# Another table of turns for the expert rows of a hybrid decoder step, and other rows given to the matrix engine

## Chip, cores and metric

One core of one Trainium2 chip. The metric is the time of one launch in microseconds on the device, lower is better. Engines are named as in the profile: PE multiplies matrices, DVE is the vector engine, ACT the scalar engine, POOL issues the expert gathers, SP issues most of the loads. All data is float32.

## What is computed

One decoder layer on 1024 prompt tokens (8 tiles of 128) and 8 sample tokens with a paged cache of 4096 positions each. Two token mixers (latent attention with 8 heads, retention with 4 heads) run side by side and are merged by gates; then each token asks a mixture of single-row experts:

```
q_abs, q_pe, ckv, krope, rq, rk, rv, rg, ga, gb = mixer_projections(xn, pos, w_in, ...)
o_lat = mla_prompt(q_abs, q_pe, ckv, krope)
o_ret, st_p = retention_prompt(rq, rk, rv, log_gamma)
hp = hp + merge_branches(o_lat, o_ret, rg, ga, gb, w_uv, ret_norm_g, w_oa, w_ob, w_out)
hp = hp + peer(rms_norm(hp, ffn_norm_g), peer_w_q, peer_sub_keys, peer_u, peer_v)
...
eid = jnp.take_along_axis(cid, top_pos, axis=-1)
act = jax.nn.gelu(jnp.einsum('thkd,td->thk', expert_u[eid], tb))
return jnp.einsum('thk,thkd->td', g * act, expert_v[eid])
```

Eight heads choose 16 of the 16384 experts each, so each token reads 128 rows of `peer_u` and 128 rows of `peer_v`, 4 KB each, from a table in device memory. The outputs are the normalised prompt and sample tokens, the new cache entries and the new retention states.

## The kernel before

The prompt tiles are taken in five units, `UNITS = [(0,), (1, 2), (3, 4), (5, 6), (7,)]`; in a unit of two tiles every weight loaded serves both. Every engine runs the same list of stages, written as generators that yield a stage's name at each step: for each tile of the unit `lat`, `uq`, `reto`, `squares`, `normed`, `keys`, sixteen times `head` (two for each attention head) and `ov`; then for the whole unit the weight stages `rg`, `oa`, `gate`, `ob`, `gate`, `merge`, `out`, `x2`, `wq`, one yield for each 512 KB part of a weight; then `pqT` and `top` (on DVE the choice of the best keys, L2156 to L2190, and the norm of the next tile), `xT`, and `linA`, the first projection of the next unit's two tiles, 24 yields, beside which DVE chooses the experts of the unit's tokens (`dve_chosen`, L2200). The sample's part follows (`pe_last` and the like), and then a tail.

The experts of a tile are worked off one unit later, beside the front work. Step s of 1044 takes u row s and v row s - 20 (LAG). A row here is one indirect DMA on POOL (L820): 128 partitions x 4 KB, 512 KB, into one of nine slots (`RING`); POOL issues u and v rows alternately and waits until the slot's last user is done (L524). A u row is dotted with the tokens on DVE (L2507). A v row is weighted and summed: on DVE into `xr` (L2535), or on PE as two 128x512 matmuls with a diagonal matrix that ACT makes (L2629, L1351). Each matmul of 512 columns is two records in the trace, so a v row on PE is four. Which of the two takes a v row is decided before the program is written, by the stage beside which its step stands (L504).

What sets the order is a table. `beside` (L843) takes one yield of the front work and then as many turns of the experts as the deal gives, and the same deal holds on PE, ACT and DVE; a turn is two steps, so two u and two v rows.

```
deals = [dealt(names, UNIT_TURNS[u], lambda i, n: BESIDE[n]) for u, names in enumerate(unit_names)]
...
stage = turn_stage[min((n + LAG) // 2, len(turn_stage) - 1)]
on_pe.append(stage in ALL_ON_PE or (stage in MOST_ON_PE and n % 3 > 0) or (stage in HALF_ON_PE and n % 2 == 1))
```

`UNIT_TURNS = (0, 64, 128, 128, 72)` (L2708) fixes how many turns a unit has; `dealt` (L481) spreads them over its yields in proportion to the weights in `BESIDE` (L2709). The sample's part has 130 turns by another table, `SAMPLE_SHARES`. POOL's own order (all gathers in turn, L814) and SP's order (all loads, L651) do not depend on the table; they run ahead as far as slots come free: nine for the rows, four for the weights (`WSLOTS`).

## Time and profile before

| | us |
|---|---|
| median of 2 runs (4255.74 to 4264.73) | 4260.23 |
| the profiled execution, its own time | 4264.73 |
| its span, first to last instruction | 4262.9 |
| PE busy in the span | 3208.6 (75%) |
| DVE busy | 2772.8 (65%) |
| POOL busy | 2390.3 (56%) |
| ACT busy | 715.5 (17%) |
| moved by DMA | 1425.11 MB, mean 334 GB/s |

The profiled execution is 2 us longer than its span and 4.5 us over the median. DMA share is the mean busy share of the core's 16 DMA engines. "issue" is time in which an engine waited for nothing that the profile shows.

### The profile page before, as it was taken

How to read it: one execution, taken by the hardware profiler on the slowest of the kernel's cores; microseconds unless marked ns; L12 is line 12 of the kernel's file. 1: busy time of each engine (PE TensorE's matmuls, PEld its weight loads, DVE VectorE, ACT ScalarE, POOL GpSimd, SP SyncE). 2: the span in 40 equal slices, each digit the busy share in tenths (PEclk: the TensorE clock that was granted, in tenths of full speed). 3: DMA queues.
4: the chain of work that ended last, by engine and by line, in shares of the span. 5: the costliest groups of instructions: out<-in, count | busy, mean ns of one | idle time of the engine just before them, and what ended most of it. 6: DMA issues, size and time to landing. Idle time of an engine off the chain costs nothing. (4 is left out here: it accounts for less than half of the span.)

```text
span 4262.9 us, 38318 instructions
## 1 busy us (share of the span) xinstructions
PE 3208.6 (75%) x10949; PEld 1586.9 (37%) x10949; DVE 2772.8 (65%) x6278; ACT 715.5 (17%) x2175; POOL 2390.3 (56%) x2069
## 2 busy tenths in 40 slices
PE   7887788897677988896868987986676678878213
PEld 4344443443233434343433343343232345555112
DVE  2156644776666767777677668866578556676676
ACT  2112210212121112111211112121011021111001
POOL 0004643336767665557776666576567556565664
PEclk8997899998786999997889999988999799899556
DMA  5766987779999998889999998999999999999996
GB/s 176 231 204 232 341 313 264 266 261 338 358 370 354 398 383 332 323 317 360 366 382 369 400 373 321 332 354 365 399 363 351 343 334 371 359 364 363 401 402 240
DMA packets 541605, 1425.11 MB, mean 334 GB/s; under 512 B 88234, under 2 KB 147251, under 8 KB 541395
## 3 DMA queue, kind: packets, MB, share of 16 engines
q0 software_dynamic: 297216, 1082.26, 67.7%
q1 hardware_dynamic: 197666, 314.45, 21.1%
q10 hardware_dynamic: 46514, 25.96, 2.1%
q8 instruction: 89, 1.46, 0.1%
q14 instruction: 120, 0.98, 0.1%
HBM read 1404.99 MB, written 17.47 MB: 334 GB/s over the span
## 5 line engine op out<-in xcount | busy, mean ns | idle before, releaser
L820 POOL DMA_INDIRECT rows<-in_peer_v_dram,pe_id x1024 | 1222.1, 1193 | 890.8 <-DVE dots L2507 599.3
L820 POOL DMA_INDIRECT rows<-in_peer_u_dram,pe_id x1024 | 1149.0, 1122 | 933.7 <-DVE pe_id L2255 294.4
L1351 PE MATMUL PS<-rows,diags 128*128 128x512 f32 x2264 | 1265.3, 698 | 468.8 <-DMA rows<-in_peer_v_dram,pe_id 405.1
L2507 DVE CUSTOM_DVE_ANT_0 rows<-rows,px 128x1024 f32<-128x1024 f32 x1024 | 1236.5, 1221 | 404.9 <-DMA rows<-in_peer_u_dram,pe_id 354.8
L1351 PEld LDWEIGHTS PS<-rows,diags 128*128 128x128 f32 x2264 | 459.6, 218 | 1082.5 <-issue 1024.2
L2535 DVE SCALAR_TENSOR_TENSOR xr<-rows,gcoef,xr 128x1024 f32<-128x1024 f32 x458 | 588.6, 1285 | 117.1 <-issue 92.7
L884 PE MATMUL PS<-wbuf,xt 128*128 128x512 f32 x800 | 406.4, 614 | 53.0 <-DMA wbuf<-in_w_in_dram 29.9
L884 PE MATMUL PS<-wbuf,z 128*128 128x512 f32 x752 | 388.0, 600 | 6.5 <-DMA wbuf<-in_w_oa_dram 4.6
L2629 ACT ACTIVATE diags<-ident,gcoef 128x128 f32<-128x128 f32 x566 | 200.7, 395 | 310.4 <-issue 141.3
L884 PEld LDWEIGHTS PS<-wbuf,xt 128*128 128x128 f32 x800 | 148.0, 195 | 245.0 <-issue 159.7
L941 PE MATMUL PS<-wbuf,xt 128*128 128x512 f32 (+1 forms) x480 | 223.5, 563 | 13.8 <-ACT xt L1451 6.9
L884 PE MATMUL PS<-wbuf,wide 128*128 128x512 f32 (+1 forms) x416 | 202.6, 601 | 32.6 <-ACT z L1451 10.4
L884 PEld LDWEIGHTS PS<-wbuf,z 128*128 128x128 f32 x752 | 144.3, 192 | 191.9 <-issue 178.0
L864 PE MATMUL PS<-ident,WK 128*128 128x128 f32 x548 | 98.1, 326 | 144.0 <-issue 45.6
L864 PEld LDWEIGHTS PS<-ident,WK 128*128 128x128 f32 x548 | 82.8, 172 | 206.9 <-issue 104.4
L949 PE MATMUL PS<-wbuf,KV 128*128 128x512 f32 (+1 forms) x288 | 134.8, 550 | 0.0
L884 PEld LDWEIGHTS PS<-wbuf,wide 128*128 128x128 f32 x416 | 80.4, 199 | 131.8 <-issue 92.0
L941 PEld LDWEIGHTS PS<-wbuf,xt 128*128 128x128 f32 x480 | 88.1, 194 | 110.4 <-issue 88.3
L1045 PE MATMUL PS<-KV,WK 128*128 128x64 f32 x576 | 90.1, 308 | 44.1 <-issue 23.4
L1574 ACT ACTIVATE WK<-PS 128x512 f32<-128x512 f32 (+3 forms) x96 | 44.1, 489 | 437.9 <-PE PS L864 252.1
L1024 PE MATMUL PS<-KV,qt 96*128 96x512 f32 (+3 forms) x192 | 88.6, 576 | 23.8 <-DVE mx L2032 12.9
L1045 PEld LDWEIGHTS PS<-KV,WK 128*128 128x128 f32 x576 | 80.4, 217 | 63.0 <-issue 36.3
(417 smaller groups left out, 2869.9 us busy)
## 6 DMA issues: line engine op xcount, KB each, us to landing
wbuf<-in_w_in_dram SPq DMA_DIRECT2D x226, 512.0 KB
wbuf<-in_peer_w_q_dram SPq DMA_DIRECT2D x88, 512.0 KB
wbuf<-in_w_out_dram SPq DMA_DIRECT2D x44, 512.0 KB
wbuf<-in_w_ob_dram SPq DMA_DIRECT2D x42, 512.0 KB
KV<-in_cache_ckv_dram SPq DMA_DIRECT2D x144, 128.0 KB
rows<-in_peer_u_dram,pe_id POOLq DMA_INDIRECT x1028, 4.1
rows<-in_peer_v_dram,pe_id POOLq DMA_INDIRECT x1024
wbuf<-in_w_oa_dram SPq DMA_DIRECT2D x24, 512.0 KB
```

The costliest lines, as they stand in the source:

```text
L820: pool.indirect_dma_start(row_slot(kind, n), None, a["peer_u" if kind == "u" else "peer_v"][0], bass.IndirectOffsetOnAxis(ap=pe_id[t % 3][ ...
L864: last = nc.tensor.transpose(b[0:m, k * n:(k + 1) * n], src, ident[0:n, 0:n])
L884: last = nc.tensor.matmul(b[:, 0:wd], lhs[x][:, (k0 + j) * P:(k0 + j + 1) * P], block_w[:, j * wd:(j + 1) * wd], start=(k0 + j == 0), stop ...
L941: last = nc.tensor.matmul(A.bank(t, "linA", i)[:, 0:wd], xt[:, (k0 + j) * P:(k0 + j + 1) * P], block_w[:, j * wd:(j + 1) * wd], start=(fir ...
L949: last = nc.tensor.matmul(other[:, 0:wd], next_lhs(t, k0 + j), block_w[:, j * wd:(j + 1) * wd], start=(first_k and j == 0), stop=(last_k a ...
L1024: last = nc.tensor.matmul(DJ.bank(t, "score", h)[:, i:i + w], qt[0:HD, h * P:(h + 1) * P], key_t[0:HD, h, i:i + w], start=True, stop=True)
L1045: last = nc.tensor.matmul(bank[6][:, h * VH:(h + 1) * VH], pt[:, k * P:(k + 1) * P], value[:, k, h * VH:(h + 1) * VH], start=(k == 0), sto ...
L1351: last = nc.tensor.matmul(bank[3 + 4 * c], diag(n), row_slot("v", n)[:, c * 512:(c + 1) * 512], start=start, stop=stop)
L1574: lambda b: nc.scalar.activation(pt[:, i * 512:i * 512 + w], b[:, 0:w], ACT.Copy))
L2507: V.tensor_tensor_reduce(out=row, in0=row, in1=px[:, :], scale=1.0, scalar=0.0, op0=ALU.mult, op1=ALU.add, accum_out=dots[:, at_:at_ + 1]) ...
L2535: V.scalar_tensor_tensor(out=y[:, :], in0=row_slot("v", n), scalar=gcoef[:, g % 2 * TOPK + k:g % 2 * TOPK + k + 1], in1=y[:, :], op0=ALU.m ...
L2629: nc.scalar.activation(diag(n), ident[:, :], ACT.Copy, scale=gcoef[:, g % 2 * TOPK + k:g % 2 * TOPK + k + 1]).then_inc(diag_ready.sem, 1)
```

## The change

Three constants at the end of the file change; no instruction's form does.

```diff
-BESIDE = {"lat": 1.0, "uq": 0.8, "reto": 1.2, "squares": 1.2, "normed": 1.2, "keys": 1.2, "head": 1.5, "ov": 1.0, "rg": 0.45, "oa": 0.45,
+BESIDE = {"lat": 1.5, "uq": 1.0, "reto": 1.5, "squares": 1.5, "normed": 1.5, "keys": 1.5, "head": 2.0, "ov": 1.5, "rg": 0.25, "oa": 0.25,
...
-ALL_ON_PE = ("lat", "uq", "reto", "squares", "normed", "keys", "ov", "merge", "x2", "pqT", "top", "xT", "linA")
-MOST_ON_PE = ("page",)
-HALF_ON_PE = ("ret", "head")
+ALL_ON_PE = ("lat", "uq", "reto", "squares", "normed", "keys", "ov", "merge", "x2", "pqT", "top", "xT")
+MOST_ON_PE = ("head", "page")
+HALF_ON_PE = ("ret",)
```

The rest of the table: gate and ob 0.45 to 0.25, merge 2.5 to 2.0, out 0.5 to 0.25, x2 2.5 to 2.0, wq 0.45 to 0.3, pqT 2.0 to 1.0, top 1.5 to 1.0, xT stays 1.0, linA 0.45 to 0.4. Worked out by the program's own rule, the turns of each unit fall on the stages like this (before, after):

| stages | unit 1 | unit 2, and unit 3 | unit 4 |
|---|---|---|---|
| lat to ov, all tiles | 35, 45 | 70, 90 | 28, 40 |
| of these head | 24, 32 | 50, 64 | 20, 28 |
| rg | 2, 1 | 3, 2 | 3, 2 |
| oa, gate, ob, gate, merge, out | 10, 5 | 20, 11 | 15, 9 |
| x2 | 2, 2 | 5, 4 | 2, 2 |
| wq | 4, 3 | 8, 4 | 6, 4 |
| pqT, top, xT | 5, 3 | 11, 7 | 9, 7 |
| linA | 6, 5 | 11, 10 | 9, 8 |
| in all | 64, 64 | 128, 128 | 72, 72 |

Of the 1024 v rows 566 are summed on PE before and 602 after. A v row beside a head goes to PE two times in three where it was one in two; beside linA it goes to DVE where it went to PE.

PE in the heads of tile 7: the score matmuls of one head (L1024), the transposes of its probabilities (L864), its values (L1045), and v rows (L1351, two matmuls each). Before:

```order
L1024 MATMUL PS<-KV,qt 128x512 x2
L1351 MATMUL PS<-rows,diags 128x512 x2
L864 MATMUL PS<-ident,WK 128x128 x8
L1045 MATMUL PS<-KV,WK 128x64 x8
L1351 MATMUL PS<-rows,diags 128x512 x2
L1024 MATMUL PS<-KV,qt 128x512 x2
L1351 MATMUL PS<-rows,diags 128x512 x2
L864 MATMUL PS<-ident,WK 128x128 x8
L1045 MATMUL PS<-KV,WK 128x64 x8
L1351 MATMUL PS<-rows,diags 128x512 x4
```

After:

```order
L1024 MATMUL PS<-KV,qt 128x512 x2
L1351 MATMUL PS<-rows,diags 128x512 x2
L864 MATMUL PS<-ident,WK 128x128 x8
L1045 MATMUL PS<-KV,WK 128x64 x8
L1351 MATMUL PS<-rows,diags 128x512 x6
L1024 MATMUL PS<-KV,qt 128x512 x2
L1351 MATMUL PS<-rows,diags 128x512 x4
L864 MATMUL PS<-ident,WK 128x128 x8
L1045 MATMUL PS<-KV,WK 128x64 x8
L1351 MATMUL PS<-rows,diags 128x512 x6
```

In these rows two or three v rows stood between the scores of two heads, and now there are four or five.

PE at the beginning of linA in unit 2, behind the transposes of the two next tiles (L864, L922); L941 and L949 multiply the same weight with the one and the other tile. Before:

```order
L1351 MATMUL PS<-rows,diags 128x512 x16
L864 MATMUL PS<-ident,WK 128x128 x8
L922 MATMUL PS<-ident,KV 128x128 x8
L941 MATMUL PS<-wbuf,xt 128x512
L949 MATMUL PS<-wbuf,KV 128x512
L941 MATMUL PS<-wbuf,xt 128x512
L949 MATMUL PS<-wbuf,KV 128x512
L1351 MATMUL PS<-rows,diags 128x512 x4
```

After:

```order
L1351 MATMUL PS<-rows,diags 128x512 x12
L864 MATMUL PS<-ident,WK 128x128 x8
L922 MATMUL PS<-ident,KV 128x128 x8
L941 MATMUL PS<-wbuf,xt 128x512
L949 MATMUL PS<-wbuf,KV 128x512
L941 MATMUL PS<-wbuf,xt 128x512
L949 MATMUL PS<-wbuf,KV 128x512
```

The v rows beside linA are gone from PE; before, two came at every second or third part of the weight, to the end of the stage.

DVE in the out stage of unit 2: the residual sums of the two halves (L2137), and dots (L2507) and v rows (L2535) between them; L2147 is the norm that follows. Before:

```order
L2137 TENSOR_TENSOR xr<-PS,xr 128x512
L2137 TENSOR_TENSOR WK<-PS,WK 128x512
L2507 ISA rows,dots<-rows,px 128x1024
L2507 ISA dots 128x1
L2535 SCALAR_TENSOR_TENSOR xr<-rows,gcoef,xr 128x1024
L2507 ISA rows,dots<-rows,px 128x1024
L2507 ISA dots 128x1
L2535 SCALAR_TENSOR_TENSOR xr<-rows,gcoef,xr 128x1024
L2137 TENSOR_TENSOR xr<-PS,xr 128x512
L2137 TENSOR_TENSOR WK<-PS,WK 128x512
L2507 ISA rows,dots<-rows,px 128x1024
L2507 ISA dots 128x1
```

After:

```order
L2535 SCALAR_TENSOR_TENSOR xr<-rows,gcoef,xr 128x1024
L2507 ISA rows,dots<-rows,px 128x1024
L2507 ISA dots 128x1
L2535 SCALAR_TENSOR_TENSOR xr<-rows,gcoef,xr 128x1024
L2137 TENSOR_TENSOR xr<-PS,xr 128x512
L2137 TENSOR_TENSOR WK<-PS,WK 128x512
L2137 TENSOR_TENSOR xr<-PS,xr 128x512
L2137 TENSOR_TENSOR WK<-PS,WK 128x512
L2147 ISA WK,stat<-xr 128x1024
L2147 ISA stat 128x1
```

The two halves of the residual stand together now, with no expert rows between them and the norm.

## Rows read from the trace of the kernel before

**Rows 1.** The page, 40 slices of the span (each 107 us), busy tenths and GB/s.
```profile
PE   7887788897677988896868987986676678878213
DMA  5766987779999998889999998999999999999996
GB/s 176 231 204 232 341 313 264 266 261 338 358 370 354 398 383 332 323 317 360 366 382 369 400 373 321 332 354 365 399 363 351 343 334 371 359 364 363 401 402 240
```

**Rows 2.** Timeline of SP: start, length and count of one run of weight loads.
```profile
1557.08 96.78 SPq L633 DMA_DIRECT2D wbuf<-in_peer_w_q_dram  x16
```

**Rows 3.** Windows, units 1 to 4 behind the heads: PE, PEld, DVE, ACT, POOL, PEclk, DMA.
```profile
587.00:728.00 141.00, 133.49 (x329) 59.91 (x327) 52.89 (x76) 18.58 (x46) 42.25 (x36) 0.99 0.82 287
728.00:814.00 86.00, 73.75 (x227) 37.45 (x228) 56.19 (x181) 19.70 (x74) 31.31 (x26) 0.94 0.75 263
814.00:858.00 44.00, 26.40 (x89) 12.92 (x88) 41.11 (x199) 13.81 (x51) 21.15 (x18) 0.89 0.70 239
858.00:954.00 96.00, 95.84 (x240) 44.48 (x239) 73.37 (x240) 9.51 (x25) 30.64 (x28) 0.98 0.77 261
1412.00:1567.00 155.00, 144.30 (x345) 64.48 (x344) 108.43 (x161) 20.30 (x51) 99.74 (x80) 0.97 1.03 401
1567.00:1670.00 103.00, 89.01 (x251) 42.97 (x251) 70.28 (x194) 20.73 (x77) 55.14 (x45) 0.93 0.93 350
1670.00:1745.00 75.00, 51.10 (x130) 21.39 (x130) 64.89 (x246) 17.01 (x60) 50.04 (x44) 0.91 0.86 309
1745.00:1864.00 119.00, 115.24 (x287) 53.09 (x285) 85.28 (x263) 14.43 (x43) 61.48 (x52) 0.99 0.87 304
2317.00:2473.00 156.00, 143.49 (x344) 61.41 (x342) 108.47 (x161) 20.05 (x51) 101.59 (x80) 0.99 1.03 400
2473.00:2572.00 99.00, 86.70 (x253) 42.46 (x253) 70.41 (x194) 20.73 (x77) 57.21 (x45) 0.95 0.97 364
2572.00:2645.00 73.00, 49.57 (x127) 20.23 (x125) 64.43 (x245) 15.07 (x52) 47.91 (x42) 0.91 0.85 309
2645.00:2754.00 109.00, 104.09 (x577) 38.60 (x576) 85.89 (x266) 19.62 (x68) 63.04 (x55) 0.98 0.94 337
2959.00:3156.00 197.00, 130.83 (x301) 53.43 (x300) 124.92 (x233) 22.29 (x68) 115.82 (x92) 0.93 1.03 400
3156.00:3330.00 174.00, 118.84 (x326) 49.51 (x326) 131.05 (x377) 30.58 (x96) 119.05 (x99) 0.88 0.91 331
```

**Rows 4.** Windows, first to eighth head of tiles 3, 4, 5, 6 and 7.
```profile
1016.00:1143.00 127.00, 79.39 (x182) 34.80 (x182) 94.18 (x163) 19.53 (x52) 93.32 (x83) 0.78 0.95 351
1228.00:1361.00 133.00, 89.60 (x221) 43.70 (x221) 89.59 (x147) 18.84 (x53) 90.18 (x87) 0.73 0.97 367
1926.00:2055.00 129.00, 84.30 (x239) 41.55 (x240) 95.72 (x161) 22.93 (x58) 95.55 (x86) 0.78 0.96 357
2135.00:2265.00 130.00, 83.35 (x263) 41.87 (x263) 91.65 (x147) 21.93 (x53) 92.10 (x89) 0.87 0.98 375
2806.00:2904.00 98.00, 76.16 (x261) 41.41 (x262) 79.40 (x139) 21.76 (x47) 72.05 (x65) 0.84 0.95 349
```

**Rows 5.** Groups by line on POOL in 1016:1143: busy us, mean ns, idle before.
```profile
L820 POOL DMA_INDIRECT rows<-in_peer_u_dram,pe_id x42 | 47.4, 1128 | 16.9 <-issue 12.7 <-remote 3.4 <-PE PS L1351 0.8
L820 POOL DMA_INDIRECT rows<-in_peer_v_dram,pe_id x41 | 46.9, 1143 | 17.1 <-issue 11.9 <-DVE dots L2507 5.2
```

**Rows 6.** Groups by line on DVE and PE in 1016:1143.
```profile
L2507 DVE CUSTOM_DVE_ANT_0 rows<-rows,px 128x1024 f32<-128x1024 f32 x44 | 53.7, 1225 | 28.5 <-DMA rows<-in_peer_u_dram,pe_id 28.4
L2535 DVE SCALAR_TENSOR_TENSOR xr<-rows,gcoef,xr 128x1024 f32<-128x1024 f32 x22 | 28.2, 1284 | 3.3 <-issue 1.9
...
L1351 PE MATMUL PS<-rows,diags 128*128 128x512 f32 x84 | 60.4, 863 | 34.2 <-DMA rows<-in_peer_v_dram,pe_id 25.7 <-issue 5.2 <-DVE fin L2552 3.3
```

**Rows 7.** Groups by line on PE in 1745:1864 (linA of unit 2).
```profile
L1351 PE MATMUL PS<-rows,diags 128*128 128x512 f32 x95 | 44.6, 612 | 3.8 <-DMA rows<-in_peer_v_dram,pe_id 3.8
```

**Rows 8.** Waits in 1016:1143: engine, line, releaser, us in total, times, longest.
```profile
ACT WK L1574 <- PE PS L864: 40.1, 4, 11.3
```

2 lines of the change are left out of this document (1 added, 1 removed).

## The prediction

> **What bounds the kernel now.** I read the page's slices first [rows 1]: the DMA engines are busy 8 tenths and more from the tenth slice to the last but one, while PE moves between 6 and 9 and falls away at the end. The time is therefore a matter of how steadily the expert gathers flow beside the rest, and I cut the span into stages (the windows view). The bounds come from the timeline: SP issues loads four parts ahead of PE, so wq of unit 2, whose first load goes out at 1557, begins at about 1567 [rows 2]; the heads are cut where DVE reads the first and the eighth head's scores.
>
> The unit of the argument is the turn: two steps of the experts, so two rows of u and two of v, four indirect DMAs of 128 x 4 KB, 2.1 MB. At the 401 GB/s of 1412:1567 [rows 3] that is 5.2 us of DMA.
>
> In the attention heads, tiles 3 to 7 [rows 4], the gathers set the pace. The stretch from the first head's maximum to the eighth's is seven heads, 14 yields, 21.9 turns in a pair unit: 127, 133, 129 and 130 us. DMA is at 0.95 to 0.98 and PE at about 65%, DVE at about 72%. POOL, which issues the gathers, is full: in 1016:1143 it is busy 93.3 us over 83 gathers, plus 24.6 us of "issue" between them, 118 of 127 us [rows 4, 5]. That is 1.42 us a gather, 5.7 us a turn. Tile 7 agrees: its score reads and transposes are the longest of all, it has 17.5 turns, and it needs 98 us, 5.6 a turn.
>
> In the weight stages of a pair unit (rg to wq, each loaded weight serves two tiles) the matrix engine is full. In unit 1, 587:728, PE is busy 133.5 of 141 us with few gathers beside it; in unit 2 the same stage takes 155 us with 80 gathers, PE 144.3, DMA 1.03 [rows 3]. PE and DMA are both nearly full there: the gathers ride almost free under the matmuls. In unit 4 (one tile) PE is at 131 of 197 us and DMA at 1.03: there a gather costs its full DMA time.
>
> After wq comes a DVE stage (lists, norms: 1670:1745, DVE 65 of 75 us, and in unit 1 41 of 44), then linA, where PE is full again (115 of 119 us) and DVE is at 85 [rows 3].
>
> **The change part by part.** Nothing is added or taken out of the work: 2048 gathers, 1024 dots and all matmuls of the weights stay. Turns move inside a unit: +10 into the tile stages (lat to ov) of unit 1, +20 in units 2 and 3 each, +12 in unit 4, 62 in all, and as many leave the stages behind them. The turns of the sample's part are unchanged. Of the v rows 36 more go to PE (566 to 602), more in the heads, none in linA.
>
> Turns into the tile stages: 62 x 5.7 = +353 us. Below this lies 5.2 (DMA alone at 401 GB/s), above it 6.1 (127 us / 83 gathers x 4), so +322 to +378. PE and DVE have room: 28 turns in seven heads are 56 v rows; two thirds of them on PE are 37, at 2.9 us each (60.4 us over 84 records, four to a v row, at that stretch's clock of 0.78 [rows 6]) 107 us, and 19 us of attention beside them (79.4 - 60.4), in 160; DVE has 56 dots x 1.23 + 19 v rows x 1.28 and some 12 of its own (94.2 - 53.7 - 28.2), 105 of 160 [rows 4, 6].
>
> Turns out of the other stages, per unit. Unit 1 (10 turns): rg one turn, which lies in the gather-paced stretch, -5; oa to out five turns less, but PE is full, 0; wq one turn, 0; lists two turns, -5 (four dots); linA see below, -8. Sum -18.
> Unit 2 (20 turns): rg -5. Out of oa to out go nine turns, which would be 47 us of DMA, but the stage ends on the 141 us of unit 1: 155 - 141 = -14. Out of x2 and wq go five: 103 us down to some 88 (unit 1 needs 86 with two turns less), -15. Lists, pqT and top lose four: unit 1 needs 44 us with five turns, unit 2 75 with eleven, so 5.2 a turn, -21. linA -5. Sum -60.
> Unit 3: -5, 156 to 141 -15, 99 to 88 -11, 73 to 54 -19, linA +5. Sum -45.
> Unit 4 (12 turns): rg -5; eight turns out of 2959:3156, DMA-bound, at 5.2, -42; three behind it in 3156:3330 at 5.7, -17 (POOL 119 us busy over 99 gathers plus 0.3 each, 149 of 174). Sum -64.
>
> linA: in 1745:1864 the v rows on PE take 44.6 us over 95 records [rows 7], 1.9 a row. 22 rows leave: PE 115 - 41 = 74 us. DVE has 85.3, of which 22 dots of 1.23 are 27; after the change 20 dots and 20 v rows of 1.28 are 50, so 58 + 50 = 108. DVE reaches some 95% at best in the list stage of unit 1 (41.1 of 44), so 114 us: the stage changes its master from PE to DVE and keeps its length, 119 to 114 in unit 2 and 109 to 114 in unit 3. Unit 1: 12 dots go (-14.8) and 10 with their v rows come (+25.1), 73.4 to 84 us, so 88 us instead of 96. If DVE stood idle as long as before (34 us) it would be 142; if DVE hid everything, PE's 74 us would be left. I take 114, next to DVE's own busy sum.
>
> Sum: +353 - 18 - 60 - 45 - 64 = +166 us. On the profiled execution's 4264.7 us that is 4431; the median of the runs shown lies 4.5 us below it, so 4426, rounded to 4425.
>
> One rule speaks for a different price of a turn. The windows show 400 and 401 GB/s over 155, 156 and 197 us [rows 3], and 351 to 375 in the heads. The Trainium skill, "DMA: Bandwidth & Descriptors", section "Where 436 GB/s comes from", puts the limit of transfers between HBM and SBUF at about 358 GB/s per core. By that rule a turn would cost 5.9 us everywhere and the heads would stand at the limit of the memory itself. The trace disagrees, since this core draws 401 for long stretches; the sum goes by POOL's 5.7.
>
> **The rivals.**
> Rival 1, faster: the heads are paced by attention's own chain (scores, maximum, exponent, transpose, values), and the gathers only fill what is left, so that further turns there cost little. The place is the heads of units 1 to 4, the price per turn decides: below 187 / 62 = 3.0 us the change is not slower, below 1.6 it is faster by over 2%. At nothing it gives 4426 - 353 = 4073. For it: ACT waits 40 us of 127 for PE's transposes [rows 8], and POOL has 8 to 17 us of waits in these stretches. Against it: with 0.3 us of issue a gather POOL is 87 to 94% full in them, and tile 7, with more attention and fewer turns, takes the same time per turn.
> Rival 2, linA comes free: DVE fits its 20 v rows into its idle time, and linA shrinks to some 77, 70 and 75 us in units 2, 3 and 1, which is 37 + 44 + 13 = 94 us less: 4331. For it: PE is at 1.00 of linA and DVE at 0.72. Against it: DVE is in order, its list steps are serial, and its busy sum alone is 108.
> Rival 3, lighter DVE, faster POOL: a gather on POOL takes 1.12 us on the mean here and 1.25 in 1412:1567, so part of it is a wait inside the instruction. If that wait came from DVE's work on two SBUF operands, v rows moved to PE would take it away, and with 1.0 us a gather a turn in the heads would fall to DMA's 5.2 us; over the 265 turns that the tile stages then hold this is -133: 4293. Against it: the 1.25 stand where DMA is at 1.03 and DVE (0.70) is no busier than in the heads (0.74), so the wait goes with DMA [rows 3, 4].
> The rule beside rival 3 is of the Trainium skill, "SBUF — State Buffer", section "Who interferes with whom": a VectorE instruction with two SBUF inputs contends with a GpSimd instruction that reads SBUF. Both the dot and the v row have two such inputs, so it would price every moved row; by the rows of the two windows I see no such price.
>
> **How the numbers follow.** A measurement of this kernel can tell some 2% from no change, 85 us: faster means under 4175, slower over 4345. Forecast 0.73, rival 1 0.07, rival 2 0.11, rival 3 0.09. Forecast alone: from head turns at 5.2 (-31) with linA half free (-47) to head turns at 6.1 (+25) and linA 20 us longer in three units (+60, of the 28 that 142 us would mean), 4345 to 4510. Rivals 2 and 3 draw the low end to 4305, the high end is cut to 4500. Faster 0.07, within 2% 0.20, slower 0.73.
>
> **What would show it.** Right: the stretch from the first to the eighth head of tiles 3 to 6 takes some 160 us instead of 130, with POOL over 90% full in it; the oa to out stage of units 2 and 3 ends at 141 us with DMA near 300 GB/s instead of 400; linA is about as long as before, with DVE at 0.9 and above and PE under 0.75; the GB/s row has deeper holes behind each unit's heads. Wrong: head stretches under 145 us (rival 1, or 3 if POOL's mean falls to 1.0), or linA under 90 us (rival 2). It would also be wrong if the weight stages got shorter than 141 us, since I hold them to be PE's.

## The result and the profile after

The changed kernel takes 4509.11 us (median of 2 runs, 4503.61 to 4514.61) against 4260.23: 1.0584 of before, 95% interval 1.0511 to 1.0658. Its profiled execution took 4466.19 us (span 4464.4), 1% less than the two timed ones; executions of the changed kernel lay between 4466 and 4515 in all, so single executions of it are read to 1% here.

The page's slices (40 of 112 us), which answer to [rows 1]:

```profile
PE   7886889887686898866776988677773667778313
DMA  5758986679999987989999977889998999999996
GB/s 172 242 187 307 357 289 220 237 256 375 363 379 363 358 283 274 330 294 349 365 371 356 334 270 278 323 320 350 371 350 303 327 346 345 369 364 350 393 398 256
```

The windows of the first to the eighth head of tiles 3 to 7, which answer to [rows 4]; the columns are the length, busy us of PE, PEld, DVE, ACT and POOL, the granted clock, DMA share and GB/s:

```profile
1042.00:1198.00 156.00, 105.24 (x243) 46.39 (x244) 98.39 (x165) 24.74 (x68) 120.33 (x107) 0.84 0.97 365
1304.00:1468.00 164.00, 111.32 (x282) 49.75 (x282) 105.39 (x188) 24.75 (x73) 120.90 (x109) 0.86 0.98 369
2011.00:2173.00 162.00, 113.32 (x304) 54.06 (x303) 101.27 (x167) 27.83 (x74) 122.05 (x110) 0.86 0.95 354
2282.00:2445.00 163.00, 114.67 (x324) 53.89 (x323) 107.80 (x188) 26.73 (x69) 120.16 (x107) 0.90 0.97 365
2980.00:3131.00 151.00, 108.92 (x330) 54.00 (x330) 98.51 (x172) 27.24 (x65) 106.14 (x97) 0.88 0.93 343
```

156, 164, 162, 163 and 151 us, where it was 127, 133, 129, 130 and 98. POOL is busy 120.3 us over 107 gathers in the first; the lines of that window, which answer to [rows 5, 6], give it another 16.2 and 15.9 us of issue, 152 of 156 us (0.98); with the issue time it is 0.93 to 0.95 in tiles 4 to 6:

```profile
L1351 PE MATMUL PS<-rows,diags 128*128 128x512 f32 x145 | 87.4, 744 | 40.0 <-DMA rows<-in_peer_v_dram,pe_id 39.7
L2507 DVE CUSTOM_DVE_ANT_0 rows<-rows,px 128x1024 f32<-128x1024 f32 x56 | 68.5, 1225 | 51.6 <-DMA rows<-in_peer_u_dram,pe_id 51.5
L820 POOL DMA_INDIRECT rows<-in_peer_v_dram,pe_id x54 | 64.2, 1189 | 16.8 <-issue 16.2 <-DVE dots L2507 0.6
L820 POOL DMA_INDIRECT rows<-in_peer_u_dram,pe_id x53 | 56.6, 1068 | 16.8 <-issue 15.9 <-PE PS L1351 0.9
```

The windows behind the heads, which answer to [rows 3]: oa to out of unit 1; oa to out, x2 and wq, lists, linA of unit 2; oa to out of unit 3; oa to wq of unit 4; and everything behind it:

```profile
620.00:761.00 141.00, 133.66 (x330) 60.09 (x328) 33.94 (x51) 18.59 (x46) 23.63 (x20) 0.99 0.69 230
1531.00:1676.00 145.00, 137.89 (x336) 62.80 (x335) 55.14 (x79) 19.38 (x48) 46.19 (x40) 0.98 0.83 293
1676.00:1776.00 100.00, 83.92 (x244) 41.55 (x244) 61.24 (x189) 21.01 (x78) 41.95 (x36) 0.91 0.78 277
1776.00:1826.00 50.00, 33.20 (x103) 15.32 (x102) 47.12 (x208) 14.25 (x52) 25.76 (x22) 0.93 0.75 258
1826.00:1937.00 111.00, 76.60 (x194) 35.35 (x192) 107.46 (x288) 7.28 (x18) 56.12 (x47) 0.85 0.86 313
2509.00:2656.00 147.00, 139.68 (x338) 63.56 (x336) 55.27 (x80) 19.39 (x48) 45.66 (x40) 0.97 0.83 291
3184.00:3356.00 172.00, 126.67 (x302) 54.03 (x300) 82.56 (x166) 22.08 (x67) 70.47 (x59) 0.93 0.95 352
3356.00:4464.00 1108.00, 633.75 (x3790) 377.78 (x3789) 763.86 (x1470) 139.81 (x489) 689.63 (x569) 0.77 0.95 345
```

Cut at the same loads as before, the two profiled executions differ like this (us; "foreseen" is the prediction's own terms for these rows):

| stage | before | after | sum of differences | foreseen |
|---|---|---|---|---|
| lat to ov and rg, units 1 to 4 | 248, 458, 453, 205 | 285, 563, 573, 267 | +323 | +333 |
| oa to out, units 1 to 3 | 140, 155, 156 | 141, 145, 146 | -20 | -29 |
| x2, wq, units 1 to 3 | 86, 103, 99 | 81, 100, 99 | -7 | -26 |
| oa to wq, unit 4 | 197 | 172 | -25 | -42 |
| lists, linA, units 1 to 3 | 140, 194, 182 | 126, 161, 163 | -66 | -53 |
| behind unit 4's wq | 1107 | 1108 | +1 | -17 |

The rest of the span, unit 0, is 4 us shorter. The loss stands where it was foreseen and has nearly the foreseen size; what came back elsewhere is 118 us instead of 167. The other signs came as foreseen: the GB/s row has deeper holes behind each unit's heads (220 and 274 GB/s where it was 261 and 317), and oa to out of units 2 and 3 runs at 293 and 291 GB/s.

### The profile page after: what moved, and what is told of

Its sections match the earlier page's. It is cut to its first block, busy times and chain, and to the rows that moved or that the text cites. A ratio compares the mean times of both kernels' runs of the same rounds, so it can differ in the third digit from the quotient of the medians.

```text
span 4464.4 us, 38637 instructions
## 1 busy us (share of the span) xinstructions
PE 3261.3 (73%) x11093; PEld 1612.4 (36%) x11093; DVE 2729.5 (61%) x6242; ACT 725.0 (16%) x2211; POOL 2390.5 (54%) x2069
## 4 chain that ended last, share of the span: by engine, by line
PE 32%; POOL 20%; DVE 17%; issue 15%; DMA 11%; another core or an unknown queue 2%; ACT 2%; SPq 0%; ACTq 0%; DVEq 0%; POOLq 0%
POOL rows L820 20%; PE PS L884 18%; DMA rows<-in_peer_v_dram,pe_id 6%; PE PS L1351 6%; DVE rows L2507 3%; DVE xr L2535 3%; PE PS L941 2%; PE PS L864 1%; DMA out_ret_s_dram<-KV 1%; DMA rows<-in_peer_u_dram,pe_id 1%; DVE WK L2248 1%; DMA wbuf<-in_w_in_dram 1%; PE PS L1268 1%; DVE WK L2251 1%
## 5 line engine op out<-in xcount | busy, mean ns | idle before, releaser
L820 POOL DMA_INDIRECT rows<-in_peer_v_dram,pe_id x1024 | 1242.3, 1213 | 1182.9 <-DVE dots L2507 899.0
L1351 PE MATMUL PS<-rows,diags 128*128 128x512 f32 x2408 | 1320.7, 688 | 472.3 <-DMA rows<-in_peer_v_dram,pe_id 414.9
L2507 DVE CUSTOM_DVE_ANT_0 rows<-rows,px 128x1024 f32<-128x1024 f32 x1024 | 1239.2, 1221 | 573.2 <-DMA rows<-in_peer_u_dram,pe_id 528.8
L820 POOL DMA_INDIRECT rows<-in_peer_u_dram,pe_id x1024 | 1129.5, 1103 | 837.3 <-DVE pe_id L2255 290.8
L1351 PEld LDWEIGHTS PS<-rows,diags 128*128 128x128 f32 x2408 | 487.1, 217 | 1130.4 <-issue 1104.2
L2535 DVE SCALAR_TENSOR_TENSOR xr<-rows,gcoef,xr 128x1024 f32<-128x1024 f32 x422 | 542.8, 1286 | 89.0 <-issue 72.0
L2629 ACT ACTIVATE diags<-ident,gcoef 128x128 f32<-128x128 f32 x602 | 209.7, 393 | 296.6 <-DVE gcoef L2524 143.4
L941 PE MATMUL PS<-wbuf,xt 128*128 128x512 f32 (+1 forms) x480 | 226.3, 569 | 22.3 <-DMA wbuf<-in_w_in_dram 9.8
L864 PE MATMUL PS<-ident,WK 128*128 128x128 f32 x548 | 92.6, 313 | 145.0 <-DVE WK L2296 46.6
L864 PE MATMUL PS<-ident,z 128*128 128x128 f32 x133 | 24.5, 323 | 181.8 <-DVE z L1954 176.2
L864 PEld LDWEIGHTS PS<-ident,WK 128*128 128x128 f32 x548 | 78.6, 165 | 199.7 <-issue 51.5
L949 PE MATMUL PS<-wbuf,KV 128*128 128x512 f32 (+1 forms) x288 | 135.1, 551 | 0.0
L941 PEld LDWEIGHTS PS<-wbuf,xt 128*128 128x128 f32 x480 | 86.5, 194 | 117.2 <-issue 79.1
L1024 PE MATMUL PS<-KV,qt 96*128 96x512 f32 (+3 forms) x192 | 89.6, 582 | 44.2 <-DVE mx L2032 32.5
L1045 PE MATMUL PS<-KV,WK 128*128 128x64 f32 x576 | 85.1, 296 | 47.5 <-issue 28.7
```

The costliest lines, as they stand in the source:

```text
L820: pool.indirect_dma_start(row_slot(kind, n), None, a["peer_u" if kind == "u" else "peer_v"][0], bass.IndirectOffsetOnAxis(ap=pe_id[t % 3][ ...
L864: last = nc.tensor.transpose(b[0:m, k * n:(k + 1) * n], src, ident[0:n, 0:n])
L941: last = nc.tensor.matmul(A.bank(t, "linA", i)[:, 0:wd], xt[:, (k0 + j) * P:(k0 + j + 1) * P], block_w[:, j * wd:(j + 1) * wd], start=(fir ...
L949: last = nc.tensor.matmul(other[:, 0:wd], next_lhs(t, k0 + j), block_w[:, j * wd:(j + 1) * wd], start=(first_k and j == 0), stop=(last_k a ...
L1024: last = nc.tensor.matmul(DJ.bank(t, "score", h)[:, i:i + w], qt[0:HD, h * P:(h + 1) * P], key_t[0:HD, h, i:i + w], start=True, stop=True)
L1045: last = nc.tensor.matmul(bank[6][:, h * VH:(h + 1) * VH], pt[:, k * P:(k + 1) * P], value[:, k, h * VH:(h + 1) * VH], start=(k == 0), sto ...
```

## The experiments

All run on the chip with the kernel before beside them. Where a result has an interval, both kernels were timed several times in turn; the others are one execution each.

**One part of the change alone.** First the table of turns without the sets:

```diff
-BESIDE = {"lat": 1.0, "uq": 0.8, "reto": 1.2, "squares": 1.2, "normed": 1.2, "keys": 1.2, "head": 1.5, "ov": 1.0, "rg": 0.45, "oa": 0.45,
+BESIDE = {"lat": 1.5, "uq": 1.0, "reto": 1.5, "squares": 1.5, "normed": 1.5, "keys": 1.5, "head": 2.0, "ov": 1.5, "rg": 0.25, "oa": 0.25,
...
```

> The new weights of the turns (62 turns more in the tile stages) with the old sets (linA all on PE, a head's v rows one in two). My theory: the turns are the loss, the sets only change which engine sets the length of linA. Head stretches of tiles 3 to 6 some 160 us as in the changed kernel, linA from its first to its last matmul about 113 us instead of 75, but the next unit begins with it; time within 20 us of the changed kernel. Rival (the sets are the loss, v rows on DVE beside linA and the sample's lists): back towards the kernel before, under 4350.

4477.49 us, 1.048 (1.0421 to 1.0539). The head stretches of tiles 3 to 6 are 158, 160, 169 and 163 us, and the weight's own matmuls of linA in unit 2 take 112, as expected. Then the sets without the table:

```diff
-ALL_ON_PE = ("lat", "uq", "reto", "squares", "normed", "keys", "ov", "merge", "x2", "pqT", "top", "xT", "linA")
-MOST_ON_PE = ("page",)
-HALF_ON_PE = ("ret", "head")
+ALL_ON_PE = ("lat", "uq", "reto", "squares", "normed", "keys", "ov", "merge", "x2", "pqT", "top", "xT")
+MOST_ON_PE = ("head", "page")
+HALF_ON_PE = ("ret",)
```

> The old weights with the new sets (linA's v rows on DVE, a head's two in three on PE). My theory: head stretches 126 to 133 us as before; linA's matmuls end after 75 us, the stage is held by DVE to 112 to 118; in all +10 to +40 over the kernel before, 4270 to 4300. Rival (the sets are the loss): +150 or more.

4301.69 us, 1.0076 (1.0049 to 1.0102); the head stretches are 127, 135, 132 and 139 us, the last a little over the expected 133. And the changed kernel once more beside the two:

> The changed kernel itself, unchanged, to read the others against it on one chip and to see how far its executions lie apart (4466, 4504 and 4515 so far). If the spread belongs to the kernel, its runs scatter by 1% again and the median lies near 4500; if the first chip was at fault, they agree within 0.3%, near 4465.

4497.78 us, 1.0543 (1.0483 to 1.0603). The parts add up (4.8 and 0.8 against 5.4%): the moved turns are the loss, the sets add a little, and the time with the table alone is 20 us under the changed kernel beside it. More than half of what the sets lose in the profiled execution (31 of 54 us) shows in one window, from the end of unit 4's wq to the end of the execution, 1137 us in the run with the sets alone, where before and after it was 1107 and 1108. Its first 140 us are the lists and linA of the sample. The same stretch of before, then both windows of the run with the sets alone:

```profile
3156.00:3296.00 140.00, 95.16 (x254) 37.94 (x253) 111.82 (x335) 28.35 (x87) 103.99 (x87) 0.93 0.92 333
```

```profile
3180.00:3320.00 140.00, 44.97 (x103) 18.91 (x104) 118.13 (x317) 18.14 (x56) 91.23 (x74) 0.67 0.82 291
3180.00:4317.00 1137.00, 637.58 (x3805) 379.96 (x3805) 771.83 (x1474) 141.59 (x494) 705.75 (x579) 0.77 0.94 342
```

DVE is busy 118 of 140 us and PE 45, where it was 112 and 95: v rows that PE had time for were given to a DVE that had little. In the changed kernel, with three turns fewer in this stage, the same sets cost nothing that shows (1108 us, and 1118 in its repeated execution).

**linA between the two engines.** On the kernel before:

```diff
-ALL_ON_PE = ("lat", "uq", "reto", "squares", "normed", "keys", "ov", "merge", "x2", "pqT", "top", "xT", "linA")
+ALL_ON_PE = ("lat", "uq", "reto", "squares", "normed", "keys", "ov", "merge", "x2", "pqT", "top", "xT")
...
-HALF_ON_PE = ("ret", "head")
+HALF_ON_PE = ("ret", "head", "linA")
```

> The kernel before with one edit: beside linA every second v row on DVE instead of none. linA's master was PE at 99 to 111 us in units 2 and 3 and becomes DVE at 112 to 118 when all v rows move; with half of them both need some 95 to 100. My theory: linA 98 us, 5 to 13 us less in each of three units, 4230 to 4255. Rival (DVE's serial choice of experts sets the stage whatever it gets): as before or up to 20 us slower.

4268.17 us, 1.0003 (0.9974 to 1.0032): the expected 4230 to 4255 us did not come. In the window of linA of unit 2, PE and DVE are at 0.86 and 0.87 where PE was at 0.97 and DVE at 0.72 [rows 3]:

```profile
1720.00:1838.00 118.00, 101.34 (x268) 47.73 (x268) 103.25 (x291) 14.91 (x45) 68.45 (x56) 0.96 0.92 337
```

From the first to the last of the weight's own matmuls it is 92 us instead of 111, but lists and linA together are only 10 and 9 us shorter in units 1 and 2 and 4 longer in unit 3, and behind unit 4's wq, where the sample's own linA stands, 17 us are lost, as with the sets alone.

**Who paces the heads: bytes?** Each gather brings 2 KB a partition instead of 4 (left out: half of each row, and so half of the experts' sums; the same row numbers are used on the table seen as rows of 2 KB, so the pieces may also be other ones than the chosen experts', with the same number of bytes), on the kernel before and on the changed one:

```diff
+            nc.gpsimd.memset(rows[:, :], 0.0).then_inc(zeroed, 1)
+            pool.wait_ge(zeroed, 2)
...
-                pool.indirect_dma_start(row_slot(kind, n), None, a["peer_u" if kind == "u" else "peer_v"][0],
+                pool.indirect_dma_start(row_slot(kind, n)[:, 0:D // 2], None,
+                                        a["peer_u" if kind == "u" else "peer_v"][0].rearrange("e (a d) -> (e a) d", a=2),
```

> The kernel before with gathers of half the bytes: 2 KB for each of the 128 partitions (the other half of each slot is zero, so the experts' sums are left out by half); instructions on all engines as before. What paces the heads? My theory, POOL's issue: 82 gathers in the seven-head stretch of tile 3 at some 1.24 us each (0.94 busy and 0.3) give 102 to 115 us, not less, against 126. Rival A, the DMA engines: half the bytes let the stretch fall to whatever attention needs, the same length in e5 and e6. Rival B, attention's chain: it stays at 120 to 126.

> The changed kernel with the same half gathers (half of the experts' sums left out). My theory, POOL's issue: 107 gathers at 1.24 give 132 to 145 us for the stretch, against 156 to 160 with whole rows. Rival A, the DMA engines: as long as in e5. Rival B: 150 or more.

4087.48 and 4371.07 us (before beside them 4235.78). The windows of tiles 3 and 4, first of before, then of the changed kernel, both with half the bytes:

```profile
1008.00:1138.00 130.00, 78.09 (x182) 35.33 (x182) 93.50 (x159) 19.53 (x51) 101.98 (x84) 0.79 0.63 181
1227.00:1357.00 130.00, 83.15 (x223) 40.52 (x222) 89.19 (x145) 18.85 (x53) 101.68 (x84) 0.82 0.63 182
```

```profile
1049.00:1208.00 159.00, 104.55 (x246) 43.75 (x246) 98.99 (x167) 24.62 (x68) 123.35 (x106) 0.87 0.63 180
1320.00:1482.00 162.00, 108.76 (x284) 48.76 (x282) 105.00 (x186) 23.82 (x70) 127.55 (x105) 0.87 0.64 184
```

With the DMA engines at 0.63 the stretches are what they were, 130, 130, 159 and 162 us (tiles 5 and 6: 129 and 129, 169 and 162), and not the 102 to 115 and 132 to 145 us of my theory. By their length alone that could be rival B, attention's chain, but POOL is full: it is busy 102 us over 84 gathers in the first, with 0.3 us between two 127 of 130 us. Most of the gain of the first run lies elsewhere, 44 us in unit 4's weight stages and 78 behind them. So in the heads the bytes alone aren't the limit, and POOL's gather is as long as ever: over the whole execution its means with half the bytes are 1261 and 1136 ns, by the groups of POOL (busy us, mean ns, idle before):

```profile
L820 POOL DMA_INDIRECT rows<-in_peer_v_dram,pe_id x1024 | 1291.6, 1261 | 728.4 <-DVE dots L2510 432.7 <-issue 294.8 <-PE PS L1354 0.9
L820 POOL DMA_INDIRECT rows<-in_peer_u_dram,pe_id x1024 | 1163.1, 1136 | 768.1 <-issue 281.9 <-DVE pe_id L2258 232.8 <-PE PS L1354 154.9
```

**What makes POOL's gather long?** In the trace of before I sorted the 2048 gathers by the DVE instructions with two inputs in SBUF (of 0.6 us or longer). The 494 beside which none ran took 0.94 us on the mean, the 1015 that began while one had more than 0.06 us to go took 1.38, and all others 0.95. The trace shows more than the means: beside a dot or a v row the gather's length follows what is left of DVE's instruction. With 0.2 to 0.3 us left it takes 1.06 us (124 gathers), with 0.8 to 0.9 left 1.67 (125), with 1.1 to 1.2 left 1.96 (65), so the gather waits until DVE is nearly done; the 63 that began together with DVE's instruction took 0.94. One gather of each kind:

```profile
1415.81 1.28 DVE L2535 SCALAR_TENSOR_TENSOR xr<-rows,gcoef,xr 128x1024 f32<-128x1024 f32 x1
1416.16 1.74 POOL L820 DMA_INDIRECT rows<-in_peer_v_dram,pe_id  x1 [5.96 <-DVE dots L2507]
1418.15 1.31 DVE L2535 SCALAR_TENSOR_TENSOR xr<-rows,gcoef,xr 128x1024 f32<-128x1024 f32 x1
1418.20 0.94 POOL L820 DMA_INDIRECT rows<-in_peer_u_dram,pe_id  x1 [0.30 <-issue]
```

So DVE's dot and v row got one input in SBUF (left out: the product with the tokens, and the adding up of the v rows):

```diff
-V.tensor_tensor_reduce(out=row, in0=row, in1=px[:, :], scale=1.0, scalar=0.0, op0=ALU.mult,
-                       op1=ALU.add, accum_out=dots[:, at_:at_ + 1])
+V.tensor_scalar(row, row, 1.0, 0.0, ALU.mult, ALU.add, accum_out=dots[:, at_:at_ + 1])
...
-V.scalar_tensor_tensor(out=y[:, :], in0=row_slot("v", n), scalar=gcoef[...], in1=y[:, :], op0=ALU.mult, op1=ALU.add)
+V.tensor_scalar(y[:, :], row_slot("v", n), gcoef[...], None, ALU.mult)
```

> The kernel before, in which VectorE's product and sum of a u row with the tokens becomes a tensor_scalar with a sum that reads the row alone, and its v row a tensor_scalar that reads the row and a coefficient alone. Left out: the product with the tokens and the adding up of the v rows. Theory (GpSimd's gather issue is lengthened while VectorE runs an instruction with two SBUF inputs; 0.95 us without such a neighbour, 1.38 us with one in the trace of before): the mean gather falls to 0.95 to 1.0 us, the stretch of a full head tile from 126 to 130 us to 104 to 112 us, the execution to 4060 to 4150 us. Rival (the 1.38 us are GpSimd's own or the DMA queue's, and merely coincide): the mean stays at 1.1 to 1.2 us, the stretches within 3 us, the execution within 1.5% of before.

The same groups, before and with one input, and DVE's v row with one input:

```profile
L820 POOL DMA_INDIRECT rows<-in_peer_v_dram,pe_id x1024 | 1222.1, 1193 | 890.8 <-DVE dots L2507 599.3 <-issue 289.0 <-PE PS L1351 2.5
L820 POOL DMA_INDIRECT rows<-in_peer_u_dram,pe_id x1024 | 1149.0, 1122 | 933.7 <-DVE pe_id L2255 294.4 <-issue 282.4 <-PE PS L1351 213.7
```

```profile
L820 POOL DMA_INDIRECT rows<-in_peer_v_dram,pe_id x1024 | 1020.0, 996 | 1097.2 <-DVE rows L2507 819.6 <-issue 269.4 <-DVE xr L2534 4.9
L820 POOL DMA_INDIRECT rows<-in_peer_u_dram,pe_id x1024 | 1007.7, 984 | 1060.3 <-PE PS L1351 316.8 <-DVE pe_id L2255 290.2 <-issue 269.2
L2534 DVE TENSOR_SCALAR xr<-rows,gcoef 128x1024 f32<-128x1024 f32 x458 | 357.1, 780 | 124.8 <-issue 95.0 <-DMA rows<-in_peer_v_dram,pe_id 16.7 <-DVE gcoef L2523 0.5
```

The mean falls from 1.19 and 1.12 to 1.00 and 0.98 us, 343 us of POOL's busy time over 2048 gathers, while DVE's dot keeps its 1.21 us. A gather that began beside the dot took 1.44 us before and takes 0.95 now, so for the dot it is the second SBUF input that lengthens the gather. For the v row it is not: its new form reads one SBUF tile, became shorter itself (0.78 us instead of 1.28), and still lengthens the 291 gathers that begin beside it to 1.11 us, again by what is left of it (1.44 with 0.6 to 0.7 us left). But the execution takes 4259.94 us (before 4251.32 beside it) and the stretches of tiles 3 to 6 take 126, 131, 121 and 128 us, the first two here:

```profile
997.00:1123.00 126.00, 82.74 (x182) 37.95 (x182) 82.31 (x161) 19.61 (x52) 82.52 (x84) 0.72 0.94 355
1205.00:1336.00 131.00, 88.01 (x221) 41.58 (x221) 78.21 (x145) 19.57 (x55) 82.21 (x85) 0.78 0.95 364
```

POOL is now at 82.5 us over 84 gathers, with the issue time 0.84 of the stretch, and the DMA engines stand at 0.94 and 0.95. My theory had the mechanism and missed its worth: the expected 104 to 112 us and 4060 to 4150 us did not come. In tiles 3 and 4 the DMA engines took over as the limit, as the next run shows; in tiles 5 and 6 they did not, since there halving the bytes as well brings nothing more.

**Both cuts.** Half the bytes and one input together, leaving out the same, on both kernels:

> The kernel before with both cuts at once: gathers of 2 KB a partition instead of 4 KB, and VectorE's two row instructions with one SBUF input. Left out: half of each row, the product with the tokens and the adding up of the v rows. Each cut alone left the stretches of the head tiles at 126 to 131 us: with half the bytes POOL's gathers and their gaps fill 97% of the stretch, with one-input rows the DMA engines are 0.94 to 0.98 busy. Theory (two ceilings of almost the same height, POOL's issue and the DMA engines' share): both cuts together let the stretch of a full head tile fall to POOL's floor, 84 gathers by 1.25 to 1.31 us, 105 to 112 us, and the execution by 100 us or more below the half-byte run's 4087, to 3900 to 4000. Rival (a third thing sets the heads: the turns stand in the engines' programs between the head's own steps and each head goes through them in a row): the stretches stay at 124 to 131 us and the execution within 40 us of 4087.

> The changed kernel with both cuts, leaving out the same. With half the bytes alone its head stretches stayed at 159 to 169 us. Theory (two ceilings of like height): 108 gathers by 1.25 to 1.31 us, 135 to 142 us instead of 156 to 163, and the execution 4150 to 4280 instead of 4371. Rival (the order of the programs sets the heads): 156 to 163 us as before, the execution within 40 us of 4371.

4165.94 and 4334.94 us (before beside them 4267.63). Tiles 3 and 4 on the kernel before, then on the changed one:

```profile
1003.00:1119.00 116.00, 74.26 (x182) 33.63 (x182) 81.55 (x160) 19.48 (x52) 80.08 (x82) 0.80 0.68 198
1210.00:1327.00 117.00, 76.05 (x220) 39.11 (x221) 76.83 (x145) 18.83 (x53) 82.60 (x83) 0.85 0.66 189
```

```profile
1037.00:1193.00 156.00, 103.57 (x242) 46.02 (x243) 88.97 (x165) 24.91 (x69) 102.01 (x106) 0.82 0.65 188
1299.00:1449.00 150.00, 107.42 (x280) 50.50 (x281) 95.77 (x188) 23.82 (x70) 102.75 (x107) 0.85 0.69 202
```

116 and 118 us, tiles 5 and 6 125 and 126; on the changed kernel 156, 150, 158 and 159. On the kernel before that lies between the theory (105 to 112) and the rival (no change), on the changed one it is the rival but for tile 4 (theory 135 to 142). POOL with its issue time is at 0.84 to 0.93 in these four windows, DMA at 0.65 to 0.69, and still the stretches fall by 0 to 15 us only. On both kernels there is a third limit close under the two. Neither execution came near its forecast (3900 to 4000 and 4150 to 4280). (4166 us is more than the 4087 of half the bytes alone; 48 of the 78 us lie behind unit 4's wq, and why stays open.)

**The slots?** Eight and seven slots for rows instead of nine, on the kernel before, and seven in the kernel with both cuts:

```diff
-    RING = 9
+    RING = 7
```

> The kernel before with eight row slots (RING) instead of nine, all else alike. Theory (the slots close a loop: a slot is taken from POOL's issue until the row's user, PE or DVE, comes to it in its own order, so the time per gather is that stay divided by the slots): a full head tile's stretch grows by 9/8, from 126 to 130 us to 142 to 146 us. Rival (throughput of POOL's issue or of the DMA engines sets the stretch, the slots only have to cover a transfer): within 5 us of 126 to 131.

> The kernel before with seven row slots. Theory: the stretches grow by 9/7, to 160 to 168 us, and the execution by 150 to 400 us. Rival: up to 10 us more for a stretch, and the execution within 60 us of before.

> Half the bytes and one-input row instructions, as in the run with both cuts (head stretches 116 to 126 us), with seven slots instead of nine. Left out: half of each row, the product with the tokens and the adding up of the v rows. Theory: with POOL's issue and DMA both cut, the stay of a row in its slot alone sets the pace, and the stretches grow by up to 9/7, to 140 to 160 us. Rival (something in the engines' own order, not the slots, keeps the stretch at 116 to 126 us): within 6 us of that with seven slots too.

4295.17, 4408.51 and 4165.10 us (before beside them 4249.37). Tiles 3 and 4 with seven slots:

```profile
1027.00:1163.00 136.00, 86.53 (x184) 38.04 (x182) 94.22 (x161) 19.54 (x51) 101.04 (x86) 0.72 0.95 342
1253.00:1393.00 140.00, 84.49 (x218) 40.15 (x219) 89.88 (x145) 18.85 (x53) 99.19 (x84) 0.79 0.91 333
```

With eight slots the stretches are 126, 131, 127 and 137 us, with seven 135 to 140, with both cuts and seven 120, 124, 129 and 131. The theory asked for 142 to 146, 160 to 168 and 140 to 160: the slots alone do not set the pace, though each stretch grows by 4 to 9 us with seven. They count elsewhere too, since the execution with seven is 159 us longer than the one beside it, where the rival allowed 60; against the trace of before it is 144 us, and 72 of these lie behind unit 4's wq.

**The engines' own row work.** On top of both cuts DVE's row instructions take 512 columns, and a v row on PE is one matmul, except where a tile's sum starts or ends (left out: as above, and half of the sums):

```diff
-                    for c in range(2):
+                    for c in range(2 if start or stop else 1):
...
+V.tensor_scalar(row[:, 0:D // 2], row[:, 0:D // 2], 1.0, 0.0, ALU.mult, ALU.add, accum_out=dots[:, at_:at_ + 1])
...
+V.tensor_scalar(y[:, 0:D // 2], row_slot("v", n)[:, 0:D // 2], gcoef[...], None, ALU.mult)
```

> The kernel with half the bytes and one-input row instructions (head stretches 116 to 126 us, 4166 us), in which the work of a turn on the engines is halved too: VectorE's row instructions take 512 columns instead of 1024, and a v row on PE is one 128x512 matmul instead of two. Left out: half of each row and of its sums, the product with the tokens and the adding up of the v rows. Theory (a head's steps go through VectorE, ScalarE and PE one after the other, and on VectorE and on PE each stands behind a turn's rows, so that a turn costs the head its VectorE part and its PE part in series, 2.9 + 2.9 us or so in that kernel): the stretches fall to POOL's floor of 84 gathers by 1.25 us, 104 to 110 us, and the execution by 60 us or more. Rival (neither engine's row work counts, the head's own steps and the handing over between engines do): 114 to 126 us as before, the execution within 40 us of 4166.

```profile
979.00:1097.00 118.00, 63.76 (x144) 28.60 (x144) 53.00 (x160) 19.34 (x52) 79.77 (x84) 0.64 0.67 197
1183.00:1298.00 115.00, 69.52 (x176) 36.96 (x175) 49.69 (x147) 18.77 (x53) 77.44 (x82) 0.62 0.67 195
```

4029.81 us (before 4252.26), 136 us less than with both cuts; the stretches are 118, 115, 117 and 115 us against 116, 118, 125 and 126. Tiles 5 and 6 fell by 9 and 11 us, so there the engines' row work was the third limit; tiles 3 and 4 did not move by more than 3 us. The theory named the limit of two of the four stretches, and none of them reached the expected 104 to 110. In tiles 3 and 4 the granted clock also fell, from 0.80 and 0.85 to 0.64 and 0.62, which may hide a gain there. All four now stand at one level: 77 to 80 us of gathers and 23 to 25 of issue are 99 to 105 of the 115 to 118 us, the rest is 14 to 17 us in three to seven waits for a slot. What holds those few slots (the head's own steps, or the coefficients of the v rows, which need all sixteen dots) was not told apart.

**The other direction.** Fewer turns beside the heads, where the change put more:

```diff
-"head": 1.5,
+"head": 0.5,
```

> The kernel before with a head's weight 0.5 instead of 1.5, so that the tile stages of a pair unit hold 50 turns instead of 70 (9.6 turns in seven heads instead of 21.9) and the stages behind them 20 more. My theory, gathers pace the heads: the stretch falls by 12.3 x 5.7 = 70 us, to 57, or to the length of attention itself if that is longer; oa to out grows from 155 to about 190, x2 and wq from 102 to 130, lists and linA from 194 to 240; in all 4200 to 4320. Rival, attention's chain paces the heads: the stretch stays over 110 us, and the kernel becomes slower by over 150 us.

> The kernel before with a head weight of 0.5 instead of 1.5, timed against the kernel before. Theory (turns in the tile stages cost 6.3 us each, and the places that receive them take the first of them at 1.2 us in oa..out, 1.7 in wq and some 5.5 in the lists): 0.975 to 0.985 of before, as in the one look. Rival (the one look was a lucky draw, what leaves the heads is paid in full elsewhere): within 1% of before.

One execution took 4155.24 us (before 4235.78), the median of the timed ones is 4183.86, ratio 0.9836 (0.9813 to 0.9859). The head stretches of tiles 3 to 6 fell to 53 to 59 us in the two profiled executions, around the 57 of my theory; the whole got faster than the 4200 to 4320 that I had expected. A pair unit's tile stages hold 50 turns instead of 70 and shrink from 458 to 338 us, 6.0 a turn. The windows of tile 3's heads, of oa to out and of lists and linA in unit 2:

```profile
982.00:1042.00 60.00, 41.12 (x124) 20.99 (x125) 43.64 (x79) 15.53 (x39) 44.34 (x41) 0.83 0.98 366
1242.00:1446.00 204.00, 155.97 (x352) 66.30 (x352) 137.58 (x204) 21.12 (x54) 143.18 (x106) 0.90 1.01 389
1560.00:1803.00 243.00, 198.89 (x477) 86.95 (x475) 178.46 (x581) 37.71 (x120) 148.22 (x127) 0.93 0.90 321
```

oa to out takes 106 gathers in 204 us, where it was 80 in 155 [rows 3] and 40 in 145 in the changed kernel. Forty gathers more cost 10 us, the next 26 cost 49, or 1 us a turn and then 7.5. This is the knee behind the result: the matmuls hide some 20 turns here and no more (the table below puts 86 gathers there, and already takes 169 us).

The five turns of x2 taken away on the kernel before:

```diff
-"x2": 2.5,
+"x2": 0.0,
```

> The kernel before with no turns at x2 (2.5 to 0; a pair unit had five there). I had taken 15 us off x2 and wq of unit 2 and 11 off unit 3 for five turns less; the changed kernel shows 3 to 6 and nothing. Theory now: wq is held by PE whatever the turns, and only the turns at x2, where no matmul covers them, cost 5.7 each: x2 and wq of units 2 and 3 fall from 102 and 99 to 70 to 80, and the turns cost the same where they went, 4250 to 4290 in all. Rival: the section stays over 90, since the norm chain of x2 holds it.

4280.71 us (before 4235.78). x2 and wq of unit 2 fall from 103 to 84 us, 3.8 us a turn, which is neither the 70 to 80 of my theory nor the rival's 90; as the execution is 45 us longer, the turns cost more where they went.

Last, a table made from these prices: 57 turns in a pair unit's tile stages, 21 in oa to out, 5 in x2, 12 in wq, 11 in the lists and 18 in linA, whose rows go to PE two times in three, or all:

```diff
-BESIDE = {"lat": 1.0, "uq": 0.8, "reto": 1.2, "squares": 1.2, "normed": 1.2, "keys": 1.2, "head": 1.5, "ov": 1.0, "rg": 0.45, "oa": 0.45,
-          "gate": 0.45, "ob": 0.45, "merge": 2.5, "out": 0.5, "x2": 2.5, "wq": 0.45, "pqT": 2.0, "top": 1.5, "xT": 1.0, "linA": 0.45,
-          "end": 0.0}
-ALL_ON_PE = ("lat", "uq", "reto", "squares", "normed", "keys", "ov", "merge", "x2", "pqT", "top", "xT", "linA")
-MOST_ON_PE = ("page",)
+BESIDE = {"lat": 1.0, "uq": 1.3, "reto": 1.4, "squares": 1.4, "normed": 1.4, "keys": 1.4, "head": 0.94, "ov": 1.8, "rg": 0.4, "oa": 0.5, "gate": 0.5, "ob": 0.5, "merge": 3.0, "out": 0.6, "x2": 2.5, "wq": 0.72, "pqT": 2.0, "top": 1.5, "xT": 1.0, "linA": 0.75, "end": 0.0}
+ALL_ON_PE = ("lat", "uq", "reto", "squares", "normed", "keys", "ov", "merge", "x2", "pqT", "top", "xT")
+MOST_ON_PE = ("page", "linA")
```

The run with all of linA's rows on PE has this table and the sets of the kernel before.

> Turns laid out by the measured prices: head 0.94, 57 of 128 turns in a pair unit's tile stages (70 in before, 87 in the changed kernel), 21 in oa to out, 5 in x2, 12 in wq, 11 in the lists, 18 in linA; linA's rows two thirds on PE. Theory (the price of a turn is that of its stage and of how many stand there): 0.96 to 0.98 of before, at least 0.3% below the kernel with the head weight at 0.5, which puts 26 turns into oa to out. Rival (PE and VectorE outside the tile stages are full, so it is only the number of turns in the tile stages that counts): no better than the kernel with the head weight at 0.5, 0.98 or above.

> The same weights with the sets of the kernel before (linA's rows all on PE). Theory (linA's section keeps its length when rows move from PE to VectorE, as in the run with linA half on PE, ratio 1.0003): within 0.5% of the run with two thirds on PE. Rival (with 18 turns in linA, PE alone is too full): 1% or more slower than that run.

4156.86 us (4148.98 to 4164.90), 0.9783 (0.9757 to 0.9809), and 4175.36 us (4171.89 to 4179.97), 0.9827 (0.9806 to 0.9849). The first is 0.6% below the kernel with the head weight at 0.5, so it isn't only the number of turns in the heads that counts; two thirds on PE beat all on PE by 0.4%, within what was expected. Tile 3's heads, and oa to out, x2 with wq, and lists with linA of unit 2 in the first:

```profile
982.00:1053.00 71.00, 50.28 (x144) 25.03 (x145) 54.98 (x97) 16.47 (x42) 51.84 (x50) 0.81 0.99 377
1273.00:1442.00 169.00, 148.86 (x345) 63.81 (x343) 114.54 (x174) 20.52 (x52) 114.85 (x86) 0.96 1.01 388
1442.00:1542.00 100.00, 86.31 (x249) 42.00 (x248) 72.20 (x160) 20.14 (x75) 68.86 (x55) 0.95 1.02 392
1542.00:1772.00 230.00, 170.45 (x424) 77.07 (x424) 202.58 (x622) 33.33 (x108) 160.97 (x132) 0.92 0.95 353
```

DMA is at 0.95 to 1.02 in all four: this is what spreading gathers evenly looks like.

## Why the prediction was right in direction and short in size

**The place and the price of the turns: right.** The tile stages were to cost +333 us with rg, and cost +323 in the profiled execution (+346 in the repeated one). The head stretches came out at 156 to 164 us against "some 160", with POOL at 0.98 in the first and over 0.9 in all. Tile 7 took more than its 5.6 us a turn: 151 us for 24.5 turns, 53 us for seven more.

**Why a turn costs 5.7 us: half right.** "the gathers set the pace" and "POOL, which issues the gathers, is full" held in that halving the bytes changed nothing. But POOL isn't the only limit. With its gather cut to 1.0 us the four stretches fell by 0 to 8 us. With the bytes cut as well they lie 3 to 15 us under before: in tiles 3 and 4 it was the DMA engines that had held the rest, in tiles 5 and 6 it was the row work on DVE and PE, which gave another 9 and 11 us. What holds tiles 3 and 4 at 115 to 118 us was not told apart. The price of 5.7 came out because three limits lie within about a tenth of one another; the prediction named one of them, and that the single one gave the right price is in part luck.

**Rival 1** (attention's chain paces the heads, turns there cost little) falls by its price: a turn costs 5 to 6 us in the stretches of tiles 3 to 6, from 10 turns to 28. That the engines' own work stands close behind the gathers, as it had it, is what both cuts showed.

**Rival 3: its mechanism was real, my argument against it wrong.** I wrote "so the wait goes with DMA". With the DMA engines at 0.63 the gather is no shorter, and with one input for DVE's two row instructions it falls to 1.0 us. "I see no such price" was a misreading of means over windows: in 1412:1567, where DMA is at 1.03, 56 of the 80 gathers began beside a two-input instruction and took 1.38 us, the other 24 took 0.94; in 1016:1143 it was 48 of 82, at 1.28, and 0.94 again for the rest. The Trainium skill, "SBUF — State Buffer", section "Who interferes with whom", says that GpSimd shares DVE's second port pair and that one of them holds it at a time. This case's trace agrees: the gather waits for what is left of DVE's dot or v row, and takes 0.94 us where none is in its way. The effect on the time is nil all the same (4259.94 us against 4251.32), since the other limits are next.

**The step that failed: the savings.** The prediction gave back 167 us behind rg's stage, the profiled execution 118 (323 - 118, and 4 us less in unit 0, make the measured +201; the repeated execution has +346 and -115, and 3 us less in unit 0). By its own terms:
- oa to out of units 2 and 3: -14 and -15 foreseen, -10 and -10 measured. The 141 us of unit 1 aren't reached with 11 turns; PE is still busy 138 of 145 us.
- x2 and wq: -15 and -11 foreseen, -3 and +1 measured, in unit 1 -5 where I had 0. I took unit 1's 86 us as the floor for both stages and all their turns; four of the five turns that left came out of wq, where they had cost next to nothing, and only one out of x2. It took x2 left empty to reach 84 us.
- unit 4's oa to wq: -42 foreseen at 5.2 us a turn, -25 measured. "DMA-bound" held only while the turns were there: 33 gathers fewer are 43 us at 401 GB/s, but the rate fell from 400 [rows 3] to 352 GB/s, with PE busy 127 of 172 us.
- behind unit 4's wq: -17 foreseen, +1 measured. With the table alone it was 1103 us, with the sets alone 1137: three turns fewer gained 4 us at most, not 17, which is less than two executions of the changed kernel lie apart here (1108 and 1118). The v rows that went to DVE in a stage where it has little time were not in the sum at all.
- lists and linA: -53 foreseen, -66 measured: the turns left a stage with DVE work only, and gave a little more than their share. "the stage changes its master from PE to DVE and keeps its length" held: in 1826:1937 DVE is busy 107.5 of 111 us and PE 76.6, 108 and 74 had been worked out.

**Rival 2** (linA comes free) fell with it: the weight's matmuls did end after 80 us instead of 111 in unit 2, but the stage didn't. (PE's share of linA in unit 2 was 0.97 before [rows 3]; the 1.00 given for it is unit 1's.)

The missed step is one error in several stages: the rate of a stage at one limit was used for all turns that leave it, though the first to leave bring it near another limit. In oa to out of the pair units that other limit is PE, by the rows; in unit 4 no engine is over 0.74 busy and the DMA engines stand at 0.95 instead of 1.03, and what holds the rest there stays open. In all 49 us of savings failed to come. In the profiled execution 10 us less in the tile stages and 4 in unit 0 stand against them, so it is 35 us over the 4431 worked out for it. The repeated execution has 52 us of savings missing and 13 us more than foreseen in the tile stages, 6.0 us a turn instead of 5.7. The median, 4509, is 84 us over the forecast and above the range, whose high end had been added up to 4510 and cut to 4500: the rest of the 84 us is that the two timed executions took 43 us more than the profiled one, and no trace of them shows where.

## What to carry to other kernels

Price work that moves between stages from both ends: the n-th unit that leaves a stage saves only as long as that stage's first limit holds, and the n-th that arrives costs nothing until its cover is used up. Two stages with different loads of the same kind (20 and 11, or 20 and 26 turns) give the knee, and the table of weights that was filled up to each knee gave 2.2% here. Where two resources stand above nine tenths of a stretch, cutting one shows only that it isn't alone: cut both before you name the bound, and expect a third.

## What the hardware showed that I had not expected

An indirect gather of 128 rows holds POOL for 0.93 to 0.95 us when nothing is in its way, plus 0.3 us to the next, with 4 KB rows and with 2 KB rows alike. A DVE instruction with two SBUF inputs that is already running lengthens it by nearly all of what that instruction has left, to 1.38 us on the mean, while DVE's dot keeps its 1.22 us. The one-input sum of a row (1.21 us) leaves the gather at 0.95; the one-input product of a row, 0.78 us long, lengthens it again, to 1.11.

With the row work halved on top of both cuts, PE in tile 3's heads was busy 64 of 118 us instead of 74 of 116, and the granted clock fell from 0.80 to 0.64 of the full 2.4 GHz, so more of it ran at 1.2 GHz. The heads' own score matmuls became slower. Their group (busy us, mean ns, over the whole execution) with both cuts, and with the halved row work:

```profile
L1027 PE MATMUL PS<-KV,qt 96*128 96x512 f32 (+3 forms) x192 | 86.4, 563 | 23.2 <-DVE mx L2035 15.2 <-issue 5.8 <-ACT qt L1560 1.5
```

```profile
L1027 PE MATMUL PS<-KV,qt 96*128 96x512 f32 (+3 forms) x192 | 113.4, 717 | 25.4 <-DVE mx L2035 15.3 <-ACT qt L1560 10.1
```

563 ns became 717: less work on PE made what was left of it slower.
